# The activations of a pair of tiles leave by one transfer of 512 KB instead of two of 256 KB

**Profile.** One profiled execution on the slowest core, in us unless ns is written; L12 is line 12 of the kernel. 1 busy time (PEld: TensorE's weight loads), 2 busy tenths in 40 slices (PEclk: granted clock), 3 DMA queues, 4 the chain that ended last, 5 costly groups with the idle time before them and its releaser, 6 DMA issues.

```text
span 1835.1 us, 25733 instructions
## 1 busy us (share of the span) xinstructions
PE 1789.2 (98%) x9402; PEld 1511.3 (82%) x9402; DVE 1261.4 (69%) x2436; ACT 750.9 (41%) x1257; POOL 1020.1 (56%) x771
## 2 busy tenths in 40 slices
PE   9999999999999999999999999999999999999998
PEld 6777778888988878787799999987786888888886
DVE  6334262113588999798777777762796998888886
ACT  5734463222333323323466666653442433333331
POOL 6531424453352647787766666665686767777410
PEclk9999999999999999999999999999999999999999
DMA  5764633234132444444344544445999999999971
GB/s 195 253 212 137 204 107 104 80 110 178 58 118 73 137 133 151 128 141 152 105 156 147 166 145 148 158 139 182 352 384 342 386 387 360 368 362 371 369 275 69
DMA packets 189967, 368.69 MB, mean 201 GB/s; under 512 B 27905, under 2 KB 109953, under 8 KB 189714
## 3 DMA queue, kind: packets, MB, share of 16 engines
q1 hardware_dynamic: 101216, 209.74, 33.9%
q10 hardware_dynamic: 53810, 89.90, 13.9%
q0 software_dynamic: 34816, 67.41, 10.1%
HBM read 305.96 MB, written 61.01 MB: 200 GB/s over the span
## 4 chain that ended last, share of the span: by engine, by line
PE 88%; DVE 5%; ACT 2%; DMA 2%; issue 2%; another core or an unknown queue 1%; POOL 0%; ACTq 0%; DVEq 0%
PE bank L560 22%; PE bank L564 22%; PE bank L563 22%; PE bank L927 17%; DMA x<-in_x 1%; PE bank L843 1%; PE bank L723 1%; PE bank L696 1%; PE bank L709 0%; DVE cand L1709 0%; DVE cand L1734 0%; DVE weight L1735 0%; PE bank L767 0%; DVE cand L1732 0%
## 5 line engine op out<-in xcount | busy, mean ns | idle before, releaser
L518 POOL DMA_INDIRECT gate_scratch<-scat_gate,scat_idx x384 | 434.3, 1131 | 211.0 <-issue 93.8
L468 POOL TENSOR_TENSOR w_lo<-stage,w_hi 128x1024 fp32r<-128x1024 f32 (+1 forms) x105 | 248.3, 2386 | 373.8 <-ACT w_hi L1008 341.0
L1008 ACT ACTIVATE w_hi<-stage 128x1024 fp32r<-128x1024 f32 (+1 forms) x284 | 292.7, 1043 | 264.0 <-PE bank L564 210.4
L560 PE MATMUL bank<-x_hi,w_lo 128*128 128x512 f32 (+1 forms) x864 | 337.5, 391 | 8.2 <-issue 4.9
L563 PE MATMUL bank<-x_lo,w_hi 128*128 128x512 f32 (+1 forms) x864 | 335.2, 388 | 0.0
L564 PE MATMUL bank<-x_hi,w_hi 128*128 128x512 f32 (+1 forms) x864 | 335.2, 388 | 0.0
L560 PE MATMUL bank<-w_hi,wt_lo 128*128 128x512 f32 x768 | 300.6, 391 | 5.3 <-DVE wt_lo L1865 3.9
L564 PE MATMUL bank<-w_hi,wt_hi 128*128 128x512 f32 x768 | 301.1, 392 | 1.8 <-issue 1.5
L563 PE MATMUL bank<-w_lo,wt_hi 128*128 128x512 f32 x768 | 300.1, 391 | 0.6 <-issue 0.6
L1613 DVE TENSOR_TENSOR w_lo<-stage,w_hi 128x1024 fp32r<-128x1024 f32 x178 | 217.0, 1223 | 106.4 <-ACT w_hi L1008 55.6
L505 POOL DMA_INDIRECT gat<-in_expert_v,eidx x128 | 148.6, 1161 | 117.3 <-DVE bank L1597 84.6
(11 more groups left out here) (287 smaller groups left out, 3135.6 us busy)
## 6 DMA issues: line engine op xcount, KB each, us to landing
stage<-in_expert_uT SPq DMA_DIRECT2D x128, 512.0 KB
stage<-in_expert_v SPq DMA_DIRECT2D x128, 512.0 KB
stage<-in_mix_stream SPq DMA_DIRECT2D x84, 512.0 KB
gate_scratch<-zeros SPq DMA_DIRECT2D x32, 768.0 KB, 7.4
act<-activation_scratch ACTq DMA_DIRECT2D x32, 768.0 KB
gates<-gate_scratch ACTq DMA_DIRECT2D x32, 768.0 KB
activation_scratch<-act_out_a ACTq DMA_DIRECT2D x64, 256.0 KB
activation_scratch<-act_out_b ACTq DMA_DIRECT2D x64, 256.0 KB
```

The source lines that it names most:

```text
L468: nc.gpsimd.tensor_tensor(w_lo[:, slot, 0:width], stage[:, slot % STAGE, 0:width], w_hi[:, slot, 0:width], ALU.subtract).then_inc(split_do ...
L518: nc.gpsimd.indirect_dma_start(out=gate_cells, out_offset=bass.IndirectOffsetOnAxis(ap=scat_idx[:, b, k:k + 1], axis=0), in_=scat_gate[:, ...
L560: ins = mm(dst, l_lo, r_hi, start=first, stop=False)
L1008: act_f(w_hi[:, slot, 0:width], stage[:, slot % STAGE, 0:width], ACT.Copy).then_inc(hi_done, 1)
```

**Old kernel.**

- median of 3 runs: 1823.27 us (1823.24 to 1827.31)
- profiled execution, its time: 1836.8 us
- profiled execution, its span: 1835.1 us
- TensorE matmul busy: 1789.2 us (98%)
- VectorE busy: 1261.4 us (69%)
- ScalarE busy: 750.9 us (41%)
- GpSimd busy: 1020.1 us (56%)
- granted TensorE clock, mean: 0.994
- stores of activations: 64 from the first buffer, 64 from the second, 256 KB each
- chain that ended last: TensorE 88% of the span, the products of the pairs (L927) 17%

**Reference program.**

```python
def peer_layer(h, w_query, sub_keys, expert_u, expert_v):
    q = jnp.einsum('td,dhq->thq', ht, w_query).reshape(T, PEER_HEADS, 2, PEER_HALF)
    scores = jnp.einsum('thpc,hpnc->thpn', q, sub_keys)
    s_top, i_top = lax.top_k(scores, PEER_TOPK)
    ...
    def block(args):
        h_blk, i_blk, g_blk = args
        u = expert_u[i_blk]
        vv = expert_v[i_blk]
        act = jax.nn.gelu(jnp.einsum('td,tkd->tk', h_blk, u), approximate=False)
        return jnp.einsum('tk,tkd->td', act * g_blk, vv)
```

**Patch.** The two buffers become one array of two rows at the same addresses. In the 32 pairs the store behind `gelu_first` is dropped, and one transfer behind `gelu_second` stores both rows. Since it signals on the second semaphore alone, a helper computes which semaphore and count say that a tile's buffer has been written out. Where a wait protected the first buffer in a pair, it now waits for the transfer of the whole pair before. The other 64 tiles keep a store each.

```diff
-        act_out = [at("act_out_a", [P, S], F32, Q + 56), at("act_out_b", [P, S], F32, Q + 58)]
+        act_both = at("act_both", [P, 2, S], F32, Q + 56)
+        act_out = [act_both[:, j, :] for j in range(2)]
...
+        def wait_written(eng, tile):
+
+            parity, count = tile % 2, tile // 2 + 1
+            if parity == 0 and PAIR_FIRST <= tile < PAIR_END:
+                parity = 1
+            elif parity == 0 and tile >= PAIR_END:
+                count -= PAIRS
+            eng.wait_ge(act_written[parity], 16 * count)
...
             def gelu_second(q):
...
-                sc.wait_ge(act_written[1], 16 * (t // 2))
+                wait_written(sc, t - 2)
...
                 gelu_first(q)
-                store_tile(PAIR_FIRST + 2 * q)
                 if more:
                     round_part(q + 1, 5)
...
                 gelu_second(q)
-                store_tile(PAIR_FIRST + 2 * q + 1)
+                t = PAIR_FIRST + 2 * q
+                sc.wait_ge(gelu_done, t + 2)
+                sc.dma_start(act_dram[t:t + 2].rearrange("e p t -> p e t"), act_both[:]).then_inc(act_written[1], 16)
...
                 if which == 0:
                     dve.wait_ge(prod_done, product_at(q, 2) + 1)
                     dve.wait_ge(kept_done, 4 * q + 1)
-                    dve.wait_ge(act_written[0], 16 * (t // 2))
+                    wait_written(dve, t - 2)
...
                     dve.wait_ge(kept_done, 4 * q + 4)
-                    dve.wait_ge(act_written[1], 16 * (t // 2))
+                    wait_written(dve, t - 1)
```

More of the change, by code:

```diff
@@ L542, in _ @@
             for parity in range(2):
-                pool.wait_ge(act_written[parity], 16 * NKEY // 2)
+                wait_written(pool, NKEY - 2 + parity)
             for k in range(CHUNK_PICKS):
@@ L1258, in gelu_tile @@
                 if t >= 2:
-                    sc.wait_ge(act_written[t % 2], 16 * (t // 2))
-                act_f(act_out[t % 2][:], bank[t % 2][:], ACT.Gelu).then_inc(gelu_done, 1)
+                    wait_written(sc, t - 2)
+                act_f(act_out[t % 2], bank[t % 2][:], ACT.Gelu).then_inc(gelu_done, 1)
             def store_tile(t):
                 sc.wait_ge(gelu_done, t + 1)
-                sc.dma_start(act_dram[t], act_out[t % 2][:]).then_inc(act_written[t % 2], 16)
+                sc.dma_start(act_dram[t], act_out[t % 2]).then_inc(act_written[t % 2], 16)
             def load_acts(u):
                 for parity in range(2):
-                    sc.wait_ge(act_written[parity], 16 * (2 * u + 2))
+                    wait_written(sc, UNIT * u + 2 + parity)
                 sc.dma_start(act[u % UNITS_HELD][:], act_dram[UNIT * u:UNIT * u + UNIT, :, 0:ND].rearrange("c p t -> p c t")
@@ L1312, in gelu_first @@
                 sc.wait_ge(joined, 3 * q + 2)
-                act_f(act_out[0][:], act_out[0][:], ACT.Gelu).then_inc(gelu_done, 1)
+                act_f(act_out[0], act_out[0], ACT.Gelu).then_inc(gelu_done, 1)
             def gelu_second(q):
```

**Forecast.** TensorE was taken to set the time in the pairs. The join moving 2.0 us, less 1.3 of slack, left 0.7 us in each of 31 pairs, 22 us, taken as 20: predicted 1843 us, range 1822 to 1866.

**After the run.** Slower: a run takes 2.8% more time than it did.

The changed kernel took 1881.36 us, the median of 3 runs (1880.47 to 1884.32), against 1823.27 us before: a ratio of 1.0276, 95% interval 1.022 to 1.0333. The prediction, 1843 us with a range up to 1866, had the direction, but a rise of 20 us where 58 were measured.

What follows compares the result with a forecast made beforehand.

Steps and rivals of the forecast that it cites:

- a ring: In the 32 pairs: store to next pair's first join to gelu to store, repeating each pair; 0.7 us in each of 31.
- the time to land: Issue of a pair's 512 KB store to its landing, amid the pair's weight loads: 4.3 us, near 1045.1 us.
- another 256 KB at 373 GB/s: The larger store's extra bytes, behind DMA engines full until about 1044.5 us: 0.7 us more.
- a floor: A 512 KB transfer needs 2.7 us from issue to landing even where little else runs.
- The slack: Per pair, against a join 2.0 us later: VectorE idle 0.69, removed issue 0.45, TensorE in hand 0.16; 1.3 us in all.
- a store landing within 3.6 us: Strongest way to the other side: slack covers the join, present copy waits shorten, kernel 1819 us; no chance of its own.
- The removed transfer issue: One ScalarE issue per pair between first gelu and kept copy: about 0.45 us of ScalarE's order, alone shortening nothing.
- TensorE was taken to need 10.0 us a pair: In the pair stage TensorE sets the time, busy in every slice: seven products of about 1.43 us, about 10.0 us.
- waits that were there already: Some pairs already wait for the kept copies, which takes back a little: 22 us becomes 20 us.

**Why the direction was right and the size wrong.**

- **The main cause was foreseen.** The time goes to a ring: the pair's single store is issued last, the next pair's first join may write the buffer only when it has landed, and everything up to the next store hangs on that join. The ring takes 6.07 us from issue to join and 6.26 us from join to the next issue, 12.33 us a pair against 10.67 before. Two runs show it. With a second set of buffers and the same 512 KB transfer a pair took 10.69 us and the kernel 1.0023 of the time before (0.9982 to 1.0063). With the old two transfers and only the wait added, a pair took 11.96 us and the kernel 1.0205 (1.0142 to 1.0269).

- **What failed is above all one term, the time to land.** The prediction put the landing 4.3 us after the issue; it was 6.07 us in the mean, 1.8 us more in each pair. It took the end of the full-rate burst of transfers, 1044.5 us in the one pair that it read, for the landing of the old 256 KB store, and added 0.7 us for another 256 KB at 373 GB/s. Three parts were short:
  - The transfer has a tail behind the burst. In that pair the last packet of the old store ended at 1045.6 us, 4.8 us after its issue and 1.1 us later than taken. The trace had the sign of it: the slice from 1045 to 1046 us still carried 10 GB/s, the last figure of the row below.
  - From the last packet to the join's start it was another 0.5 us (median of 31; 0.46 to 0.84).
  - 256 KB more cost 0.9 us in the mean, not 0.7: issue to join was 5.18 us with the wait and two stores of 256 KB, and 6.07 with one of 512. In one pair of the changed kernel the burst ran at 246 to 363 GB/s from 1043 to 1047 us, not at the 373 of the slice that the prediction took.

```profile
1045.00:1046.00 1.00, 1.00 (x11) 1.00 (x10) 0.57 (x2) 0.76 (x3) 0.94 (x1) 1.00 0.04 10
```

- **Why landing takes so long.** About half of it is the place behind the pair's two weight loads, 1 MB in all. Their first packet starts 0.2 us ahead of the store's issue. With them the store's first packet starts 2.9 us after its issue and its last ends at 5.7; with SyncE holding the loads back until the store had landed, it was 0.9 and 2.4 (medians). Issue to join fell by that from 6.34 to 3.06 us, and the kernel took 0.9991 of the time before (0.9953 to 1.0029), with the wait still in place. The other half is what a store takes alone. The prediction had 2.7 us as a floor, from another 512 KB transfer where little else ran, and 3.06 us is near it. The Trainium skill, page "DMA: Bandwidth & Descriptors", section "Queues, rings and completion order", says that each DMA engine goes round between the queues that have work, a packet at a time. By that the store would have had its turns amid the loads, the first as soon as the packet under way was through. In the trace of the changed kernel the first turn came late: in one pair the store was issued at 1042.5 us and its first packet record started at 1046.0, and the loads, on the way since 1042.4, ended at 1046.9. Why it came so late no run here shows.

- **The slack was about right, and so was the rest of the ring.** The prediction found 1.3 us that could cover a later join: idle time of VectorE, the removed issue, and time that TensorE had in hand. With the other numbers of the prediction that gives 10.0 + 0.7 - 4.3 = 6.4 us from join to the next issue; 6.26 us were measured. It also said that a store landing within 3.6 us would be covered, and with the loads held back it landed in 3.06 and was. The removed transfer issue was said to shorten nothing by itself, and with the wait out of the way (the second set of buffers) nothing was gained.

- **A second, smaller miss runs the other way.** TensorE was taken to need 10.0 us a pair, with 2 us in all for waits that were there already. The mean before was 10.67 us, 20 us more over the stage that were there to be covered. TensorE was idle for 11.7 us of the 330.7, and the last pair alone took 15.8 us, with the clock at half for 6.8 us. With the landing sized right and the base left at 10.0, the sum would have been 6.07 + 6.4 - 10.0 = 2.5 us a pair, 77 us in all, too much. Against the mean it is 1.66 us, 51.5 us. Without that last pair the means are 10.50 before and 12.30 after, 1.80 us more.

- **The halved clock looks like a follower, not a cause.** Of the 51.5 us more in the stage, TensorE is idle for 35 (47.0 us against 11.7), and is busy for 16 more (335.3 us against 319.0), since its products run slower at half clock. The trace after has 12 stretches of half clock in the pair stage, where before had none until its last pair. Eleven of them follow an idle stretch of TensorE. In the three pairs in which such a stretch lies whole between join and store, this way took 7.1 us instead of the 5.9 to 6.0 of the quickest. But the loads were not slowed with it: their first packet started 1.3 us ahead of the store's issue instead of 0.2, and the next issue to join took 4.06, 4.72 and 4.06 us instead of 6.34. The two pairs around such a stretch took 24.0, 24.1 and 24.7 us, about twice the mean of 12.33. This is read from the trace; no run kept the clock up. The Trainium skill, page "TensorE: Matmul & The Clock Gate", section "What's actually happening", says that the clock of the array is set by how busy it has been of late. The trace agrees: the granted clock falls from 1.00 to 0.50 within two slices of the one in which TensorE did nothing.

**What to carry to other kernels.**

Two transfers merged into one leave when the later half is ready, so the earlier half's buffer comes free late. Before merging, add up the ring: the time from the issue until the waiting instruction can start, plus the time from that first write into the buffer to the next issue. If the sum is longer than what a round takes now, the difference is paid each round, unless there is a second buffer.

Size the landing from the last packet of a transfer in the same place of the same kernel, with whatever loads are issued just ahead of it, and not from the slice in which the burst ends. If the ring is too long, the order of the transfers was as good a lever here as a second buffer: holding back loads that had time took 3.3 us out of it.

Take the mean of the rounds as the base, not what the bound engine needs without a wait. Here that was put at 10.0 us and the mean was 10.67.

**What the runs showed of the hardware.**

- A store of 512 KB issued some 0.2 us behind the first packet of 1 MB of loads from another queue had its first packet start 2.9 us after the issue, against 0.9 us with the loads held back, and its last end at 5.7 us against 2.4.
- From the end of a store's last packet to the start of the instruction that waited for it, 0.5 to 0.6 us in the medians of three kernels.
- In a ring bound by a store, three rounds with TensorE at half clock were followed by a join 1.6 to 2.3 us sooner after the issue than the median: the loads that compete with the store had started 1.3 us ahead of it instead of 0.2.
